# Block-diagonal products of a two-layer decoder trunk, each as two 64-row by 64-output products

**Profile.** The page is one execution under the profiler, slowest core; times in us unless marked ns, Lnnn a source line. Parts: engine busy times, 40 slices in busy tenths (PEclk is TensorE's granted clock), DMA queues, the critical chain, the costliest instruction groups (busy, mean ns, idle before and its releaser), DMA issues.

```text
span 963.3 us, 17682 instructions
## 1 busy us (share of the span) xinstructions
PE 942.7 (98%) x6964; PEld 880.9 (91%) x6964; DVE 718.5 (75%) x958; ACT 526.0 (55%) x701; POOL 43.7 (5%) x85
## 2 busy tenths in 40 slices
PE   6999999999999999999999999999999999999997
PEld 6799989999998999999979999899999799999996
DVE  4969867867687878887785976787758877677666
ACT  4445856445457655454673475754345675554553
POOL 0000100000010000000000000000000000000000
PEclk9799999999999999999999999999999999999999
DMA  9895757775574676766646774757667555555451
GB/s 353 296 321 182 245 186 253 226 251 202 173 275 143 218 250 250 264 240 201 206 161 182 241 250 151 248 187 257 203 207 263 175 164 186 190 184 192 136 203 54
DMA packets 134428, 206.38 MB, mean 214 GB/s; under 512 B 6496, under 2 KB 104800, under 8 KB 134240
## 3 DMA queue, kind: packets, MB, share of 16 engines
q1 hardware_dynamic: 122704, 162.08, 51.1%
q0 software_dynamic: 11520, 41.95, 11.9%
q10 hardware_dynamic: 144, 1.51, 0.4%
HBM read 204.47 MB, written 1.05 MB: 213 GB/s over the span
## 4 chain that ended last, share of the span: by engine, by line
PE 88%; DVE 5%; DMA 3%; ACT 1%; SPq 1%; issue 1%; DVEq 0%; ACTq 0%
PE banks L1695 78%; DVE w_lo L1109 2%; DMA h<-in_ada_rows 1%; DMA raw<-in_w_in 1%; PE banks L1711 1%; PE banks L1981 1%; PE banks L1984 1%; PE banks L1719 1%; SPq L463 1%; PE banks L1825 1%; PE banks L1807 1%; PE banks L1991 1%; PE banks L1725 1%; PE banks L1844 1%; DVE EF L1597 1%
## 5 line engine op out<-in xcount | busy, mean ns | idle before, releaser
L1695 PE MATMUL banks<-h_lo,w_hi 128*128 128x256 f32 x1504 | 426.5, 284 | 1.0 <-DVE w_lo L1109 0.8
L1695 PE MATMUL banks<-h_hi,w_lo 128*128 128x256 f32 x1504 | 421.3, 280 | 0.0
L1695 PE MATMUL banks<-h_hi,w_hi 128*128 128x256 f32 x1504 | 420.9, 280 | 0.0
L1695 PEld LDWEIGHTS banks<-h_lo,w_hi 128*128 128x128 f32 x1504 | 284.2, 189 | 4.3 <-issue 2.0
L1695 PEld LDWEIGHTS banks<-h_hi,w_lo 128*128 128x128 f32 x1504 | 284.4, 189 | 2.3 <-issue 1.4
L1695 PEld LDWEIGHTS banks<-h_hi,w_hi 128*128 128x128 f32 x1504 | 284.2, 189 | 0.0
L1109 DVE TENSOR_TENSOR w_lo<-raw,w_hi 128x2048 fp32r<-128x2048 f32 x96 | 219.4, 2290 | 57.2 <-ACT w_hi L598 56.7
L598 ACT ACTIVATE w_hi<-raw 128x2048 fp32r<-128x2048 f32 x96 | 182.6, 1912 | 99.9 <-PE banks L1695 76.8
L1597 DVE SCALAR_TENSOR_TENSOR EF<-banks,par,EF 128x254 f32<-128x254 f32 (+1 forms) x176 | 76.8, 478 | 57.1 <-ACT EF L961 52.4
L1621 DVE TENSOR_TENSOR w_lo<-raw,w_hi 128x2048 fp32r<-128x2048 f32 x42 | 96.0, 2285 | 19.8 <-ACT w_hi L980 19.8
L980 ACT ACTIVATE w_hi<-raw 128x2048 fp32r<-128x2048 f32 x42 | 80.4, 1914 | 35.0 <-PE banks L1695 35.0
(11 more groups left out here) (282 smaller groups left out, 1243.4 us busy)
## 6 DMA issues: line engine op xcount, KB each, us to landing
raw<-in_w_in SPq DMA_DIRECT2D x52, 1024.0 KB, 6.1
raw<-in_ffn_w_up SPq DMA_DIRECT2D x44, 1024.0 KB, 5.1
adw<-in_ada_rows POOLq DMA_DIRECT2D x80, 512.0 KB, 4.8
raw<-in_ffn_w_down SPq DMA_DIRECT2D x22, 1024.0 KB, 4.8
raw<-in_w_out SPq DMA_DIRECT2D x8, 1024.0 KB, 7.1
raw<-in_ret_wo SPq DMA_DIRECT2D x4, 1024.0 KB, 6.1
raw<-in_lru_wo SPq DMA_DIRECT2D x4, 1024.0 KB, 7.5
raw<-in_mla_wo SPq DMA_DIRECT2D x4, 1024.0 KB, 7.6
```

The source lines that it names most:

```text
L1695: ins = MM(ps, lhs, rhs, start=first and n == 0, stop=last and n == 2)
```

**Starting point.**

- time, median of 3 runs: 967.05 us (964.86 to 967.68)
- the profiled execution: its own time, its span: 964.95 us, 963.3 us
- mean granted TensorE clock: 0.989
- TensorE products busy: 942.7 us (98%)
- TensorE weight loads busy: 880.9 us (91%)
- VectorE busy: 718.5 us (75%)
- ScalarE busy: 526.0 us (55%)
- DMA, mean rate: 214 GB/s
- chain that ended last: TensorE, VectorE, DMA: 88%, 5%, 3%

**Reference program.**

```python
D_MODEL, SEQ, DEPTH = 1024, 256, 2
LRU_WIDTH, LRU_BLOCKS, LRU_BLOCK = 512, 8, 64
RET_HEADS, RET_DK, RET_DV, MLA_ROPE = 8, 64, 64, 32

def apply_rope(x, cos, sin):
    half = x.shape[-1] // 2
    x1, x2 = x[..., :half], x[..., half:]
    y = jnp.concatenate([x1 * cos - x2 * sin, x1 * sin + x2 * cos], axis=-1)
    return y.astype(x.dtype)

def rglru_branch(xb, gb, conv_w, conv_b, wa, ba, wx, bx, lam):
    xc = causal_dwconv(xb, conv_w, conv_b)
    xblk = xc.reshape(bsz, s, LRU_BLOCKS, LRU_BLOCK)
    r = jax.nn.sigmoid(jnp.einsum('bsnh,nhk->bsnk', xblk, wa).reshape(bsz, s, LRU_WIDTH) + ba)
    i = jax.nn.sigmoid(jnp.einsum('bsnh,nhk->bsnk', xblk, wx).reshape(bsz, s, LRU_WIDTH) + bx)
    ...

def retention_branch(q, k, v, g, cos, sin):
    q = apply_rope(q.reshape(bsz, s, RET_HEADS, RET_DK), cos[:, :, None, :], sin[:, :, None, :]).astype(f32)
    k = apply_rope(k.reshape(bsz, s, RET_HEADS, RET_DK), cos[:, :, None, :], sin[:, :, None, :]).astype(f32)
    ...
    mu = jnp.mean(y, axis=-1, keepdims=True)
    var = jnp.mean(jnp.square(y - mu), axis=-1, keepdims=True)
    y = ((y - mu) * lax.rsqrt(var + EPS)).reshape(bsz, s, RET_HEADS * RET_DV).astype(g.dtype)
    ...
```

**Patch.** A helper takes the table, the moving operand and the bank, and issues a product for rows and outputs 0 to 63 and another for rows and outputs 64 to 127, each with the whole width of the moving operand. Five places use it: rotate (8 products of 512 columns in the two layers), lru_gate (16 of 256), the two centerings (4 of 512) and the turn of the latent queries (2 of 512). The signal goes up with the second of the two. The turn of the latent key (L1860) is not changed, nor is any table, wait or bank.

```diff
+            def by_blocks(ps, blocks, moving):
+
+                for r in (slice(0, 64), slice(64, P)):
+                    ins = MM(ps[r], blocks[r, r], moving[r], start=True, stop=True)
+                return ins
+
...
-                    MM(PS[:, (2, 4, 5, 0)[i], :], rot_r, flat2(tmp, i % 2), start=True, stop=True).then_inc(rot_ps.s, 1)
+                    by_blocks(PS[:, (2, 4, 5, 0)[i], :], rot_r, flat2(tmp, i % 2)).then_inc(rot_ps.s, 1)
...
-                        ins = MM(PS[:, (5, 0, 3, 1)[i], T * b:T * b + T], wbd[:, i // 2, t, :], EF[:, t, :], start=True, stop=True)
+                        ins = by_blocks(PS[:, (5, 0, 3, 1)[i], T * b:T * b + T], wbd[:, i // 2, t, :], EF[:, t, :])
...
-                MM(PS[:, 5, :], center, flat2(tmp, 0), start=True, stop=True).then_inc(ry_ps.s, 1)
+                by_blocks(PS[:, 5, :], center, flat2(tmp, 0)).then_inc(ry_ps.s, 1)
                 uq(1)
                 pe.wait_ge(ry_ev.s, ry_ev.at(l, 2))
-                MM(PS[:, 0, :], center, flat2(tmp, 1), start=True, stop=True).then_inc(ry_ps.s, 1)
+                by_blocks(PS[:, 0, :], center, flat2(tmp, 1)).then_inc(ry_ps.s, 1)
...
-                MM(PS[:, 4, :], rot_m, rot_tmp.rearrange("p a b -> p (a b)"), start=True, stop=True).then_inc(qt_ps.s, 1)
+                by_blocks(PS[:, 4, :], rot_m, rot_tmp.rearrange("p a b -> p (a b)")).then_inc(qt_ps.s, 1)
```

**Predicted.** TensorE was taken to bound the stretch of rotations and gates. The 967.05 us before plus 3.2 us for 16 visits to the divided array gave 970.2 us, range 966.6 to 975.0.

**Outcome.** Change in run time: +0.6%.

| | before | after |
|---|---|---|
| time, median | 966.75 us (964.86 to 967.68, 8 runs) | 972.7 us (969.58 to 974.82, 8 runs) |
| ratio, 95% interval | | 1.006 (1.0047 to 1.0073) |
| span of the profiled execution | 963.3 us | 971.2 us |
| mean granted TensorE clock | 0.989 | 0.988 |

A forecast was written before the change was run, and what follows sets the result against it.

The forecast's parts named there:

- TensorE sets the pace there: In the rotations and gates TensorE is busy 47.80 of 48.00 us, so its delay reaches the end almost whole.
- quadrants run side by side and save nothing: At the divided products, disjoint quadrants overlap like two heads' products, but both still stream all columns, so nothing is saved.
- The price of a visit: Going in and out of the divided array at the changed products: 0.17 to 0.22 us each, 2.7 to 3.5 us together.
- the number of visits: 16 visits: per layer rotations 0 and 1 together, five single products and two groups of gates.
- The strongest way to no slowdown: At the quadrants, no switch needed or hidden under the next block's first load: 967.1 us; within 0.3% had chance 0.42.

**Why the prediction was right in direction and too small.**

The kernel became slower by 5.95 us in the median (0.6%, interval 0.47 to 0.73%), for the most part because TensorE now goes into the divided array 8 times more in each layer, and each such visit costs about 0.34 us: 0.14 us on the way in and 0.20 us on the way out. In the profiled execution that made 4.6 us between the first rotation and the attention scores of the two layers. Nothing is won for it. The rest of the median isn't traced to one cause (see What remains, below).

**That TensorE sets the pace there: right.** The rotations, the gates and the blocks between run on a TensorE that is busy all but without a gap. The way from the first rotation to the attention scores grew from 101.1 to 103.4 us in each layer; 2.4 to 2.5 us of switches went in and 2.3 came out. About 0.1 us of the difference is a short wait for ScalarE behind the last of them, which the kernel before had (0.53 us for two small products, then 0.44) and the later arrival no longer shows.

**That quadrants run side by side and save nothing: right.** The two 64x64 products start at the same time, and with one of them left out a lone product of 512 columns took 1.00 us, as with both. The full-array product took 0.86 us, and its zeros cost nothing: 512 columns took 0.86 us and 256 took 0.43, so the time goes by the columns streamed. Cut by columns in place of quadrants, with just as many products, the kernel took 967.6 us against 966.23 (ratio 1.0012, 1.0000 to 1.0023), and its chain showed 0.2 us of extra time, so the number of instructions isn't the cause either.

**The price of a visit: this step failed.** The prediction put it at 0.17 to 0.22 us, from how much longer the products of two heads took than they would fully side by side, and came to 3.2 us for 16 visits. The visit costs 0.34 us, which makes 5.4 us for 16. It is 0.2 us less in each layer, as the first centering stands right behind products for single heads (128 rows by 64 outputs): TensorE had to leave their shape there before as well. So the chain holds some 5.0 us of switches, of which 4.6 come out between the first rotations and the scores. What was missed is the exit. It is booked on the next block, and the profile of the kernel before showed it already: 48 full-array products took 5.60 us behind the rotations and 5.80 us behind the products for single heads. The prediction read the pieces of the small products alone, and never compared the blocks behind them. The forecast came as near as it did because the number of visits was right; the price of one was little more than half of what it costs.

**That it is the switch, and no part of the columns:** with the quadrants used twice in each 512-column product, for half of its columns, a lone product took 1.37 us, the block behind still 5.80, and the kernel 975.55 us. With halves of 128 rows by 64 outputs a lone product took 1.01 us, but 0.86 right behind products for single heads, which have that same shape. So the loss follows the border between two shapes.

**The strongest way to no slowdown, a switch that is free or hidden under the next block's first load: it did not happen.** The trace shows why it didn't hide: no weight load is pulled over the border. The last full-array product started at 80.29 us, the quadrants' loads only at 80.50, and the next full-array load at 81.50, when the quadrants had been streamed. Before, that load stood 0.43 us behind the start of the rotation, while the rotation was still streaming.

**What remains.** The median's 5.95 us and the switches' 4.6 to 5.0 agree within the interval (4.5 to 7.1 us), and a repeated timing of the same kernel gave 1.0051 (1.0028 to 1.0073), that is 4.9 us. But another cause isn't ruled out. In the profiled execution the first rotation already stood 2.8 us late, before any changed product. With the second layer alone divided it was on time, and the kernel lost 1.3 us in the median (1.0018, 1.0006 to 1.0030); with both layers divided it lost 5.4 us beside the same kernel before. That leaves 3 to 4 us for the first layer, whose switches make 2.3. The intervals are too wide to settle it, so how much of the late start is in the median stays open.

**What to carry to other kernels.**

A block-diagonal table cost the full array nothing extra here, as the time went by streamed columns. So cutting it into quadrants should pay only if the quadrants then stream different columns at once, so that fewer are streamed in all; no run here tried that. Count the borders between array shapes, and put products of one shape next to each other: here each visit cost 0.34 us, and a product that stood behind others of its own shape paid no entry. When a cost is read from neighbours, compare the block behind them as well: here the exit, 0.20 us of the 0.34, was booked on it.

**What the runs showed of the hardware beside that.**

The granted clock can go either way behind the same work. Behind the 20 one-column products of the norms' sums, the next block of 48 products took 7.25 to 7.29 us at a granted clock of 0.76 to 0.77 in 12 of the 16 profiled layers, and 5.71 us at 1.00 in four: both layers of the kernel that used the quadrants twice in each 512-column product, the first layer of the kernel with halves of 128 rows by 64 outputs, and the second layer of the kernel with only that layer divided. It is 1.55 us each time, as much as four or five visits, so single totals of kernels that differ by 2 us say little and the pieces of the chain say more.

The 2.8 us by which the first rotation was late appear with another order of two loads, and with the clock. By stretch, before and then after (us; busy us and count of PE, PEld, DVE, ACT, POOL; granted clock; DMA share; GB/s):

```profile
40.00:43.00 3.00, 3.00 (x9) 2.32 (x8) 2.54 (x3) 0.39 (x1) 0.00 (x0) 0.58 0.02 8
55.00:60.00 5.00, 5.00 (x46) 5.00 (x45) 2.76 (x3) 1.36 (x4) 0.00 (x0) 1.00 1.05 313
```

```profile
40.00:43.00 3.00, 3.00 (x14) 2.41 (x14) 2.78 (x3) 1.03 (x3) 0.00 (x0) 1.00 0.02 6
55.00:60.00 5.00, 1.20 (x11) 0.99 (x10) 2.46 (x2) 4.37 (x5) 0.00 (x0) 1.00 0.55 171
```

Before, TensorE ran at 0.58 around 40 us; after, at 1.00, so it finished the first value product sooner. ScalarE, which waits for it, issued the load of the constant tables (1472 KB) at 42.21 us and not 43.75. With that it stood ahead of SyncE's load of a weight block (1024 KB) and no longer behind it (start, us; before, then after, where the last line is ScalarE's start on that block):

```profile
42.80 0.38 SPq L480 DMA_DIRECT2D raw<-in_w_in  x1
43.75 0.39 ACTq L744 DMA_DIRECT2D cst<-shape_constants  x1
```

```profile
42.21 0.39 ACTq L744 DMA_DIRECT2D cst<-shape_constants  x1
42.57 0.38 SPq L480 DMA_DIRECT2D raw<-in_w_in  x1
55.60 1.91 ACT L598 ACTIVATE w_hi<-raw 128x2048 fp32r<-128x2048 f32 x1 [10.02 <-DMA raw<-in_w_in]
```

The weight block landed 5.5 us after its issue before, and 13.0 us after, at 55.57. ScalarE and VectorE could split it only then, and TensorE stood still for 3.8 us, until 59.9. Behind that the granted clock was mostly lower: from 60 us to the first rotation 0.87 after the change and 0.81 and 0.82 in two of the other kernels, but 1.00 in the kernel with halves of 128 rows by 64 outputs, which stood still as well.

With the late block the first rotation stood at 71.13 us without the lower clock and at 72.90 to 73.90 with it, against 69.91 to 70.08 us without the late block. A faster stretch thus ended in a later one. That the table load ahead is what slowed the weight block is argued from the order of times and wasn't tried. In eight profiles the two things went together each time: with the tables issued first, the block took 12.7 to 13.1 us, and with the block first 5.4 to 5.5. The former were all five profiles in which the first layer was divided in any way, with a granted clock of 1.00 from 40 to 43 us, and the latter all three in which it was not, with 0.50 to 0.58, though the same instructions run up to there. Whether the kernel has a hand in it or chance has stays open; it is no part of the 5.0 us of switches above.
